# Hybrid decoder step on eight cores: the 31-tap convolution as four-tap matmuls on shifted copies, x stored from the feed-forward's region, a new order of steps

## The chip, the cores and the metric

One Trainium2 chip, eight cores that run the same program, each on its own part of the batch (one prompt sequence of 2048 tokens and 16 sample sequences of 8). No core talks to another. The metric is the device time of the slowest core, in microseconds (us).

## What is computed

Two layers. Each has four mixers that share one input projection, an output projection, and a gated feed-forward, with an RMSNorm before and after each half. Cut to what matters here:

```python
for l in range(DEPTH):                                   # 2
    h = rmsnorm(x, norm_mix_pre[l])
    (a_b, a_c, a_u, b_p, c_q, c_f, c_i, c_g, d_a, d_g) = jnp.split(h @ w_in[l], 10, axis=-1)
    ...                                                  # mixers A, B, C -> ya, yb, yc
    u = d_a * jax.nn.sigmoid(d_g)
    yd, buf = causal_dwconv(u, s_conf[:, l], conf_dw[l])          # width 31, one filter per channel
    yd = jax.nn.silu(layernorm(yd + conf_b[l], conf_ln_g[l], conf_ln_b[l]))
    mix = jnp.concatenate([ya, yb, yc, yd], axis=-1) @ w_out[l]
    x = x + rmsnorm(mix, norm_mix_post[l])
    h = rmsnorm(x, norm_ffn_pre[l])
    ff = (jax.nn.silu(h @ w_gate[l]) * (h @ w_up[l])) @ w_down[l]
    x = x + rmsnorm(ff, norm_ffn_post[l])
```

The model width is 1024, each mixer has 256 channels, the feed-forward 2816. Mixer C (HGRN2) is a chunked recurrence with a matrix state.

## The kernel before

Features lie on partitions, tokens along the free dimension. A core's tokens are cut into four tiles of 544 columns (512 of the prompt, 32 of the samples). With two layers that makes eight tile passes, g = 0 to 7; g // 4 is the layer. The program runs iterations i = 0 to 9. In iteration i the mixers of pass i are interleaved with the feed-forward of pass i-1, and with the tail of pass i-2 (its last norm and residual add). Every engine walks the same list of steps in its own merge order: `PLACES` (L187) holds for each engine and iteration one character per feed-forward step, the number of mixer steps to put before it. `schedule` (L236) builds the order from it. The feed-forward steps are 22 pairs g, u (gate and up, 16 matmuls each) and 16 half steps d (down, 22 matmuls each).

Weights: GpSimd's queue streams all of them from HBM as float32, cast to bfloat16 on the way, in units of 128x1024, into nine slots `WR`. A slot is loaded again when TensorE has used its unit. They are not kept on chip: each pass reads them all again.

x: two buffers `XB` (one for even passes, one for odd). SyncE's queue loads x of pass i into `XB[i % 2]` and stores the result of pass i-2 from there (`load_x`, `store_x`, L1258). ScalarE squares x for the norm (`sq`), TensorE sums the squares (`stats1`), VectorE makes H, and the input projections follow. In the tail VectorE's step `r4` adds the normed feed-forward into XB in place. `store_x(i-2)` waits for each of the eight pieces, then `load_x(i)` waits for each piece's store to have landed. ScalarE takes its steps in order: `sq` of pass i stands between the `g` steps of pass i-1, whose result in PSUM it must also fetch (TMPF).

The 31-tap convolution (mixer D) of the prompt's 512 columns: for each of two channel blocks c, 31 matmuls of a 128x128 diagonal matrix `DIAG[:, c, k]` with the columns k to k+511 of `UDp`, all summed in one PSUM bank (`cv`, L546, cut into parts of 10, 10 and 11 by `CONV_PARTS`). `DIAG` is built by VectorE once per layer, in passes 0 and 4 (`diag`, L901: 62 multiplications of the identity with a filter tap). VectorE computes the samples' convolution itself. The steps around it: `da` and `da2` write the convolution's input, `pa` and `pb` do the pooling of mixer B, `bw` multiplies its result, `cq` and `cf` are projections of mixer C, `ln1` the layer norm's sums, `v`, `ca`, `cb` the recurrence (chunks 0 to 4), `hn` its norm, `wo` the output projection. The buffers of the mixers (Z, UDp, SIG and others) lie in `FFR`, the region that holds the feed-forward's result `FF` later.

In a middle iteration TensorE's order runs (G, U, D are the feed-forward's, with their numbers):

```
stats4 G0 U0 ... G6 U6 G7 stats1 U7 G8 U8 G9 U9 ac0 au0 ... da1 G11 cv00 bw0 U11 cq0 cv01 G12 bw1 cv02 cf0 cv10 cq1 cv11 cf1 cv12
U12 ln1 G13 U13 G14 U14 G15 U15 gg0 gg1 G16 U16 v0 v1 v2 ca0 G17 ca1 U17 cb0 ca2 cb1 G18 ca3 U18 cb2 ca4 G19 cb3 U19 cb4 G20 hn
U20 G21 U21 wo0 ... wo6 D00 wo7 D01 stats2 D10 ... D40 stats3 D41 ... D71
```

## Time and profile before

| what | us |
|---|---|
| median of 3 runs | 1936.38 (1935.94 to 2028.54) |
| the profiled execution | 1934.49 |
| its span on the slowest core (core 3) | 1932.9 |
| spans of all cores | 1913.6 to 1932.9 |

The span runs from the first to the last instruction of the slowest core; 1.6 us of the execution lie outside it. The longest of the three runs, 2028.54, was disturbed and is not compared. In the rows further on, PE is TensorE, PEld its weight loads, DVE VectorE, ACT ScalarE, POOL GpSimd and SPq SyncE's instruction queue. L90 is the helper through which every matmul goes, so groups are told apart by the tiles they read and write.

### The profile page before, as it was taken

Reading aid. Unit: us, or ns where it says so; the run is one execution under the profiler, and the core shown is the slowest. Engines: PE = TensorE matmul, PEld = TensorE weight load, DVE = VectorE, ACT = ScalarE, POOL = GpSimd, SP = SyncE. Lnnn points to the kernel's source line nnn. Section 1 sums busy time; section 2 is a strip of 40 time slices with the busy share of each in tenths; the row PEclk is TensorE's granted clock in tenths of the full one; section 3 lists DMA queues with packets and bytes.
Section 4 is the critical chain, followed back from the end, with each engine's and each line's share of the span. In section 5 each row is a group of like instructions: output and inputs, shape, how many; then the busy total and the mean of one; then the engine's idle time right before and its main releaser. Section 6 shows DMA issues by size and latency. Waiting matters only on the chain.

```text
span 1932.9 us, 37137 instructions; the slowest of 8 cores (1913.6 to 1932.9 us)
## 1 busy us (share of the span) xinstructions
PE 1724.0 (89%) x14048; PEld 1353.0 (70%) x14048; DVE 856.5 (44%) x1911; ACT 789.7 (41%) x1203; POOL 409.4 (21%) x774
## 2 busy tenths in 40 slices
PE   4867999969999699996998969999799979999996
PEld 2544777858678577885766857787577857778885
DVE  5545543336434365352742625534356334543412
ACT  2444364332644226532263323553245423644211
POOL 2101222212122121221211211122112222112220
PEclk9967999989999899998998989999899999999998
DMA  9424977898669997898865987689866898767995
GB/s 193 72 45 67 130 106 105 123 195 129 93 97 136 189 138 106 114 150 169 132 89 73 156 166 106 94 116 166 160 99 103 120 185 140 118 106 119 182 143 107
DMA packets 134956, 243.40 MB, mean 126 GB/s; under 512 B 16256, under 2 KB 25600, under 8 KB 134784
## 3 DMA queue, kind: packets, MB, share of 16 engines
q0 software_dynamic: 110880, 197.38, 71.0%
q1 hardware_dynamic: 23904, 43.66, 7.3%
q8 instruction: 116, 1.90, 0.4%
q14 instruction: 56, 0.46, 0.1%
HBM read 416.62 MB, written 21.69 MB: 227 GB/s over the span
## 4 chain that ended last, share of the span: by engine, by line
PE 73%; ACT 8%; DVE 8%; DMA 6%; issue 4%; SPq 1%; DVEq 0%; ACTq 0%; POOLq 0%
PE pf L90 40%; PE pm L90 32%; ACT L96 4%; DMA XB<-x 3%; DMA XB<-xT 2%; DVE NTMP L107 2%; DVE XB L99 2%; ACT TMPF L96 1%; ACT MR L96 1%; DVE ACTB L99 1%; DVE FFR L99 1%; ACT SQM L96 1%; SPq L126 1%; ACT FFR L96 1%; ACT RSTM L96 1%
## 5 line engine op out<-in xcount | busy, mean ns | idle before, releaser
L90 PE MATMUL pf<-HF,WR 128*128 128x272 bf16 x5632 | 699.2, 284 | 110.6 <-ACT TMPF L96 109.9
L90 PEld LDWEIGHTS pf<-HF,WR 128*128 128x128 bf16 x5632 | 553.4, 99 | 235.2 <-issue 121.8
L90 PE MATMUL pf<-ACTB,WR 128*128 128x272 bf16 x2816 | 331.4, 279 | 0.0
L99 DVE TENSOR_TENSOR ACTB<-pf,TMPF 128x544 bf16<-128x544 f32 x176 | 127.3, 723 | 436.1 <-PE pf L90 282.2
L90 PEld LDWEIGHTS pf<-ACTB,WR 128*128 128x128 bf16 x2816 | 275.3, 98 | 50.8 <-issue 0.2
L90 PE MATMUL pm<-H,WR 128*128 128x272 bf16 x2304 | 284.6, 282 | 23.4 <-DVE MIX L99 5.9
L90 PEld LDWEIGHTS pm<-H,WR 128*128 128x128 bf16 x2304 | 225.8, 99 | 78.8 <-issue 33.8
L96 ACT ACT_TABLE_LOAD x146 | 187.3, 1283 | 135.0 <-PE pm L90 85.1
L96 ACT ACTIVATE TMPF<-pf 128x544 f32<-128x544 f32 x176 | 109.7, 623 | 257.6 <-PE pf L90 233.6
L96 ACT ACTIVATE MR<-pm 128x544 f32<-128x544 f32 (+4 forms) x184 | 93.9, 524 | 226.9 <-PE pm L90 226.7
L126 POOL DMA_DIRECT2D WR<-w_up_u x176 | 94.9, 539 | 408.0 <-PE pf L90 293.8
L126 POOL DMA_DIRECT2D WR<-w_down_u x192 | 101.7, 539 | 274.9 <-PE pf L90 211.2
L126 POOL DMA_DIRECT2D WR<-w_gate_u x176 | 93.9, 534 | 309.1 <-PE pf L90 204.5
L96 ACT ACTIVATE SQM<-XB 128x544 bf16<-128x544 f32 x128 | 81.4, 654 | 160.2 <-DMA XB<-x 78.6
L126 POOL DMA_DIRECT2D WR<-w_in_u x160 | 84.5, 531 | 284.5 <-PE pm L90 154.1
L90 PE MATMUL pm<-MIX,WR 128*128 128x272 bf16 x1024 | 126.4, 285 | 8.5 <-DMA WR<-w_out_u 5.7
L107 DVE SCALAR_TENSOR_TENSOR NTMP<-MR,PAR,RSTM 128x544 f32<-128x544 f32 x64 | 49.9, 779 | 173.9 <-ACT RSTM L96 173.9
L90 PEld LDWEIGHTS pm<-MIX,WR 128*128 128x128 bf16 x1024 | 101.6, 100 | 31.2 <-issue 10.7
L90 PE MATMUL pm<-FFR,DIAG 128*128 128x512 bf16 x496 | 116.8, 383 | 2.1 <-DVE FFR L99 2.1
L99 DVE TENSOR_TENSOR XB<-XB,NTMP 128x544 f32<-128x544 f32 x128 | 92.8, 725 | 13.7 <-DVE NTMP L107 0.5
L96 ACT ACTIVATE FFR<-pf 128x544 f32<-128x544 f32 x64 | 39.9, 623 | 143.8 <-PE pf L90 143.8
L90 PE MATMUL pm<-SQM,ONEB 128*128 128x272 bf16 x448 | 65.5, 293 | 26.0 <-ACT SQM L96 25.0
(114 smaller groups left out, 1344.8 us busy)
## 6 DMA issues: line engine op xcount, KB each, us to landing
WR<-w_gate_u POOLq DMA_DIRECT2D x176, 256.0 KB, 6.3
WR<-w_up_u POOLq DMA_DIRECT2D x176, 256.0 KB, 6.0
WR<-w_in_u POOLq DMA_DIRECT2D x160, 256.0 KB, 5.3
WR<-w_down_u POOLq DMA_DIRECT2D x128, 256.0 KB, 5.9
WR<-w_out_u POOLq DMA_DIRECT2D x64, 256.0 KB, 4.4
WR<-w_down_u POOLq DMA_DIRECT2D x64, 192.0 KB, 6.9
XB<-xT SPq DMA_DIRECT2D x32, 272.0 KB, 14.6
x<-XB SPq DMA_DIRECT2D x32, 272.0 KB, 10.3
```

Of the source, the lines that this page charges most:

```text
L90: return Ins(self.h and self.h.matmul(out, lhsT=lhsT, rhs=rhs, start=start, stop=stop))
L96: return Ins(self.h and self.h.activation(out=out, in_=in_, func=func, **kw))
L99: return Ins(self.h and self.h.tensor_tensor(out=out, in0=in0, in1=in1, op=op))
L107: return Ins(self.h and self.h.scalar_tensor_tensor(out=out, in0=in0, scalar=scalar, in1=in1, op0=op0, op1=op1))
L126: return Ins(self.h and self.h.dma_start(out=out, in_=in_))
```

## The change

- **Convolution.** `UDX` holds, for each channel block c and each group b of 32 channels, four copies of the input, shifted by 0 to 3 columns, on four groups of 32 partitions. One matmul with K = 128 rows (4 taps x 32 channels) and 32 output columns then does four taps of 32 channels. For each c there are 8 rounds q of 4 matmuls (b = 0 to 3), each of 512 columns, which write the PSUM partitions 32b to 32b+31 of one bank. `cv` is one step without parts and has moved behind `cf0` and `cq1`.
- **The copies** are made by SyncE's queue: per pass and c 16 DMAs of 32 partitions x 540 bfloat16 (34.6 KB) from SBUF to SBUF (`spread_ud`), after `da` has written `UDp` and the last pass's `cv` has read `UDX`.
- **The filters.** `DIAG` and its 124 multiplications go. `DWX` (128 x 2048 bfloat16) is made by one multiplication per layer (`dw`). A memset of `UDX` is added at the start. PAR and CST grow by 128 and 32 columns.
- **x.** `r4` writes its sum to `FF` and the store reads it there. SyncE waits for the add of piece k, loads the next x into that piece of `XB` at once, then stores piece k. Loads of layer 1 wait for the store of the same pass of layer 0. The first users of the region (`ac0`, `au0`) wait for all eight stores; the last feed-forward's results wait for the stores too.
- **Banks.** `cv` uses banks 2 and 3 (before 0 and 1), `cq` and `cf` bank 0 (before 2).
- **Orders.** `PLACES` is new for all three engines. All middle iterations now have nearly the same rows. TensorE's in a middle iteration:

```
G0 stats4 U0 ... G8 U8 G9 stats1 U9 G10 U10 G11 U11 ac0 au0 ... da1 bw0 G13 cq0 U13 G14 U14 G15 bw1 cf0 cv0 cq1 cv1 cf1
U15 G16 ln1 U16 gg0 gg1 G17 U17 G18 U18 G19 U19 G20 v0 v1 v2 ca0 ca1 cb0 ca2 cb1 ca3 cb2 ca4 cb3 U20 G21 cb4 U21 hn
D00 D01 wo0 ... wo7 D10 stats2 D11 ... D41 stats3 D50 ... D71
```

ScalarE's `sq` steps stand behind G5, G6, G7 and G8 (before behind G3 to G6); VectorE's `r4` steps behind U0 to U3 (before: two ahead of U0, the last two behind U2).

```diff
-    st += [("cv", g, 0, 0), ("bw", g, 0), ("cq", g, 0), ("cv", g, 0, 1), ("bw", g, 1), ("cv", g, 0, 2), ("cf", g, 0)]
-    st += [("cv", g, 1, 0), ("cq", g, 1), ("cv", g, 1, 1), ("zb", g, 0), ("cf", g, 1), ("cv", g, 1, 2)]
+    st += [("bw", g, 0), ("cq", g, 0), ("bw", g, 1), ("cf", g, 0), ("cv", g, 0), ("cq", g, 1), ("cv", g, 1), ("zb", g, 0), ("cf", g, 1)]
...
-        "0d0000000000000005000055a22bc00020062121220071a0000005000000",
+        "0d000000000000000005000055b100090c2000000c02208a000000500000",
...
-            def cv(g, c, part):
-                lo, hi = CONV_PARTS[part]
-                if lo == 0:
-                    mbank.take(pe, ("Dc", g, c), c, 1, act_done, ("z", g, c))
-                    pe.wait_ge(dve_done, ("diag", g // NTILE, c))
-                    pe.wait_ge(dve_done, ("ud", g, c))
-                f = mbank.of(("Dc", g, c))
-                for kk in range(lo, hi):
-                    mm = pe.matmul(f, DIAG[:, c, kk, :], UDp[:, c, kk:kk + 512], kk == 0, kk == 30)
-                if hi == 31:
-                    mm.then_inc(pe_done, ("Dc", g, c))
+            def cv(g, c):
+                f = mbank.take(pe, ("Dc", g, c), 2 + c, 1, act_done, ("z", g, c))
+                pe.wait_ge(dve_done, ("dw", g // NTILE))
+                pe.wait_ge(udx_in[c], ("udx", g))
+                for q in range(8):
+                    for b in range(4):
+                        mm = pe.matmul(f[32 * b:32 * b + 32], DWX[:, (c * 4 + b) * 8 + q, :], UDX[:, c, b, 4 * q:4 * q + 512], q == 0, q == 7)
+                mm.then_inc(pe_done, ("Dc", g, c))
...
-            def diag(g, c, q):
+            def dw(g):
                 l = g // NTILE
                 if l == 1:
-                    dve.wait_ge(pe_done, ("Dc", 3, c))
-                dve.wait_ge(id_in, "id")
-                for kk in range(4 * q, min(4 * q + 4, 31)):
-                    dve.ts(DIAG[:, c, kk, :], IDB, pc(P_DW + (l * 2 + c) * 31 + kk), ALU.mult).then_inc(
-                        dve_done, *([("diag", l, c)] if kk == 30 else []))
+                    dve.wait_ge(pe_done, ("Dc", 3, 1))
+                dve.tt(DWX[:], CST[:, C_I4:C_I4 + 32].unsqueeze(1).broadcast_to([128, 64, 32]),
+                       PAR[:, P_DX + 64 * l:P_DX + 64 * l + 64].unsqueeze(2).broadcast_to([128, 64, 32]), ALU.mult).then_inc(
+                           dve_done, ("dw", l))
...
-            def load_x(g):
-                for k in range(8):
-                    if g >= 2:
-                        sp.wait_ge(x_out[g % 2][k], ("x", g - 2))
-                    src = xT if g < NTILE else x1_d
-                    sp.dma(XB[g % 2][:, k], src[:, g % NTILE, k, :]).then_inc(x_in[g % 2][k], ("x", g))
-
-            def store_x(g):
+            def load_x(g, k):
+                src = xT if g < NTILE else x1_d
+                if g >= NTILE:
+                    sp.wait_ge(x_out[k], ("x", g - NTILE))
+                sp.dma(XB[g % 2][:, k], src[:, g % NTILE, k, :]).then_inc(x_in[g % 2][k], ("x", g))
+
+            def store_x(g, k):
                 dst = x1_d if g < NTILE else yT
-                for k in range(8):
-                    sp.wait_ge(dve_done, ("x4", g, k))
-                    sp.dma(dst[:, g % NTILE, k, :], XB[g % 2][:, k]).then_inc(x_out[g % 2][k], ("x", g))
+                sp.dma(dst[:, g % NTILE, k, :], FF[:, k]).then_inc(x_out[k], ("x", g))
+
+            def spread_ud(g, c):
+                sp.wait_ge(dve_done, ("udp", g, c))
+                if g == 0:
+                    sp.wait_ge(dve_done, "udx0")
+                else:
+                    sp.wait_ge(pe_done, ("Dc", g - 1, c))
+                for s in range(4):
+                    n = 540 if s < 3 else 539
+                    for b in range(4):
+                        sp.dma(UDX[32 * s:32 * s + 32, c, b, 0:n], UDp[32 * b:32 * b + 32, c, s:s + n]).then_inc(udx_in[c], ("udx", g))
...
                 if i >= 2:
-                    store_x(i - 2)
+                    for k in range(8):
+                        sp.wait_ge(dve_done, ("x4", i - 2, k))
+                        if i < 2 * NTILE:
+                            load_x(i, k)
+                        store_x(i - 2, k)
...
+                for c in range(2):
+                    spread_ud(i, c)
```

## Rows read from the trace of the kernel before

**Rows 1.** The page: busy us, share of the span and instructions of each engine.
```profile
PE 1724.0 (89%) x14048; PEld 1353.0 (70%) x14048; DVE 856.5 (44%) x1911; ACT 789.7 (41%) x1203; POOL 409.4 (21%) x774
```

**Rows 2.** Chain of work that ended last (start us, us, what): passes 2, 4, 5, 6, 7.
```profile
408.03 16.58 DMA XB<-xT
...
871.42 16.53 DMA XB<-x
...
1110.46 17.02 DMA XB<-x
...
1349.06 15.77 DMA XB<-x
...
1579.15 16.16 DMA XB<-x
```

**Rows 3.** Timeline of TensorE, iterations 7 and 8 (start us, us, what [idle before <-releaser]).
```profile
1596.81 10.87 PE L90 MATMUL pf<-HF,WR 128*128 128x272 bf16 x80 [15.44 <-ACT TMPF L96]
1607.52 2.02 PE L90 MATMUL pm<-SQM,ONEB 128*128 128x272 bf16 x16
...
1647.62 2.33 PE L90 MATMUL pm<-FFR,DIAG 128*128 128x512 bf16 x10
1649.78 0.39 PE L90 MATMUL pm<-MR,PWB 128*128 128x272 bf16 x2
...
1797.52 74.29 PE L90 MATMUL pf<-HF,WR 128*128 128x272 bf16 x640 [0.40 <-ACT TMPF L96]
```

**Rows 4.** Timeline of TensorE, iteration 7: the recurrence (cb0), then a feed-forward step.
```profile
1701.29 0.25 PE L90 MATMUL pm<-AT,V 128*64 128x128 bf16 x2
1701.47 0.23 PE L90 MATMUL pm<-MR,SBD 128*128 128x128 bf16 x1
1701.63 0.25 PE L90 MATMUL pm<-AT,V 128*64 128x128 bf16 x2
...
1701.97 0.25 PE L90 MATMUL pm<-V,KTOK 128*64 128x64 bf16 x4
1702.15 3.69 PE L90 MATMUL pf<-HF,WR 128*128 128x272 bf16 x16
```

**Rows 5.** Groups by shape: weight loads of 32 columns (count, busy us, mean ns).
```profile
L90 PEld LDWEIGHTS pm<-WR,H 128*32 128x32 bf16 x64 | 5.5, 96 | 2.3 <-issue 1.7
```

**Rows 6.** Timeline of VectorE, pass 0: the filters of both blocks.
```profile
28.58 5.12 DVE L103 TENSOR_SCALAR DIAG<-IDOB,PAR 128x128 bf16<-128x128 bf16 x31
...
43.87 5.13 DVE L103 TENSOR_SCALAR DIAG<-IDOB,PAR 128x128 bf16<-128x128 bf16 x31
```

**Rows 7.** Timeline of SyncE's queue, iteration 7: x, and a small output.
```profile
1565.14 13.18 SPq L126 DMA_DIRECT2D yT<-XB  x8
1578.41 11.66 SPq L126 DMA_DIRECT2D XB<-x  x8
...
1657.63 0.42 SPq L126 DMA_DIRECT2D conf_pT<-UDT  x1
```

**Rows 8.** Landing: x loads issued from 1586 to 1590.5 us, then conf_pT's two DMAs.
```profile
DMA to landing us min/median/max: 11.1/11.9/12.7
...
DMA to landing us min/median/max: 4.1/4.2/4.3
```

**Rows 9.** Stretches: us, busy of PE, PEld, DVE, ACT, POOL, clock, DMA share, GB/s.
```profile
1583.00:1588.00 5.00, 0.00 (x0) 0.00 (x0) 0.00 (x0) 0.00 (x0) 0.00 (x0) 0.81 1.09 219
...
1840.00:1860.00 20.00, 20.00 (x175) 16.89 (x174) 3.62 (x5) 3.74 (x6) 5.80 (x11) 1.00 0.97 155
```

**Rows 10.** Timeline of TensorE, pass 0, no feed-forward between: ca0, ca1, end of cb3.
```profile
113.21 0.28 PE L93 MATMUL pm<-IDOB,MR 128*128 128x128 bf16 x2
...
114.53 0.28 PE L93 MATMUL pm<-IDOB,MR 128*128 128x128 bf16 x2
...
125.54 0.32 PE L90 MATMUL pm<-V,KTOK 128*64 128x64 bf16 x4
```

**Rows 11.** Timeline of TensorE, iteration 4: a wait for weights.
```profile
1056.49 5.80 PE L90 MATMUL pm<-MIX,WR 128*128 128x272 bf16 x32 [5.66 <-DMA WR<-w_out_u]
```

More of the change, by code:

```diff
@@ L26 @@
 C_IW = 740
-NCST = 742
+C_I4 = 742
+NCST = 774
 P_G1, P_G2, P_G3, P_G4 = 0, 16, 32, 48
@@ L37 @@
 P_DW = 100
-NPAR = 224
+P_DX = 224
+NPAR = 352
 NSLOT = 9
@@ L157, in mixer_steps @@
     if g % NTILE == 0:
-        diag = [("diag", g, c, q) for c in range(2) for q in range(8)]
-        a = a[:2] + diag[:8] + a[2:8] + diag[8:] + a[8:]
+        a = a[:2] + [("dw", g)] + a[2:]
     st += a
-    st += [("cv", g, 0, 0), ("bw", g, 0), ("cq", g, 0), ("cv", g, 0, 1), ("bw", g, 1), ("cv", g, 0, 2), ("cf", g, 0)]
-    st += [("cv", g, 1, 0), ("cq", g, 1), ("cv", g, 1, 1), ("zb", g, 0), ("cf", g, 1), ("cv", g, 1, 2)]
+    st += [("bw", g, 0), ("cq", g, 0), ("bw", g, 1), ("cf", g, 0), ("cv", g, 0), ("cq", g, 1), ("cv", g, 1), ("zb", g, 0), ("cf", g, 1)]
     st += [("p1a", g), ("zb", g, 1), ("ln1", g), ("p1b", g, 0), ("p1b", g, 1), ("ln2", g), ("p1c", g, 0), ("p1c", g, 1), ("ln3", g),
@@ L361, in build_program @@
         NTMP = [sb("NTMP%d" % i, [128, W], F32) for i in range(2)]
-        DIAG = sb("DIAG", [128, 2, 31, 128], BF16)
+        DWX = sb("DWX", [128, 64, 32], BF16)
+        UDX = sb("UDX", [128, 2, 4, 540], BF16)
         CST = sb("CST", [128, NCST], F32)
@@ L459, in build_program @@
         x_in = [[Tally("x_in%d_%d" % (b_, k), 16) for k in range(8)] for b_ in range(2)]
-        x_out = [[Tally("x_out%d_%d" % (b_, k), 16) for k in range(8)] for b_ in range(2)]
+        x_out = [Tally("x_out%d" % k, 16) for k in range(8)]
         sa_in, sb_in, sd_in = Tally("sa_in", 16), Tally("sb_in", 16), Tally("sd_in", 16)
@@ L466, in build_program @@
         hp_out = Tally("hp_out", 16)
-        outs = [t for b_ in x_out for t in b_] + hs_out + [cpa_out, cpb_out, cpd_out, csa_out, csb_out, csd_out, hp_out]
+        udx_in = [Tally("udx_in%d" % c, 16) for c in range(2)]
+        outs = x_out + hs_out + [cpa_out, cpb_out, cpd_out, csa_out, csb_out, csd_out, hp_out]
         tallies = [pe_done, act_done, dve_done] + w_in_slot + [cst_in, par_in, pw_in, id_in, sa_in, sb_in, sd_in]
-        tallies += [t for b_ in x_in for t in b_] + sh_in + outs
+        tallies += [t for b_ in x_in for t in b_] + sh_in + udx_in + outs
         mbank, fbank = Banks(PM), Banks(PF)
@@ L754, in dg, with cv @@
                 act.act(halves(SIG[:]), ps_all(mbank.of(("Dg", g, c))), AF.Sigmoid).then_inc(act_done, ("sig", g, c))
-            def cv(g, c, part):
-                if part < 2:
-                    return
+            def cv(g, c):
                 act.wait_ge(pe_done, ("Dc", g, c))
@@ L918, in au @@
                 t, f = g % NTILE, mbank.of(("Au", g, c))
-                if g >= 2:
-                    dve.wait_ge(dve_done, ("x4", g - 2, 7))
+                if g >= 2 and c == 0:
+                    for k in range(8):
+                        dve.wait_ge(x_out[k], ("x", g - 2))
                 if t == 0:
@@ L1201, in hm, with add_norm @@
                     dve.tt(MIX[:, 4 + p], NTMP[p][:], SG[:, p], ALU.mult).then_inc(dve_done, ("mixC", g, p))
-            def add_norm(g, k, src, gcol, R, x):
+            def add_norm(g, k, src, gcol, R, out, x):
                 nt = ntmp(k % 2, (x, g, k))
                 dve.stt(nt, src, pc(gcol), R, ALU.mult, ALU.mult).then_inc(dve_done, ("nt", x, g, k))
-                X = XB[g % 2][:, k]
                 dve.wait_ge(dve_done, ("nt", x, g, k))
-                dve.tt(X, X, nt, ALU.add).then_inc(dve_done, (x, g, k))
+                dve.tt(out, XB[g % 2][:, k], nt, ALU.add).then_inc(dve_done, (x, g, k))
             def r2(g, k):
@@ L1237, in vector @@
             dve.memset(AT[:].rearrange("p a b c -> p (a b c)"), 0.0).then_inc(dve_done)
+            dve.memset(UDX[:].rearrange("p a b c -> p (a b c)"), 0.0).then_inc(dve_done, "udx0")
             dve.memset(S0BD[:].rearrange("p a b c -> p (a b c)"), 0.0).then_inc(dve_done)
@@ L1276, in sync @@
             sp.dma(PAR[:], par_d).then_inc(par_in, "par")
-            load_x(0)
+            for k in range(8):
+                load_x(0, k)
             sp.dma(CST[:], cst_d).then_inc(cst_in, "cst")
@@ L1280, in sync @@
             sp.wait_ge(dve_done, ("H", 0, 7))
-            load_x(1)
+            for k in range(8):
+                load_x(1, k)
             for i in range(2 * NTILE + 2):
@@ L1284, in sync @@
                 if i >= 2:
-                    store_x(i - 2)
+                    for k in range(8):
+                        sp.wait_ge(dve_done, ("x4", i - 2, k))
+                        if i < 2 * NTILE:
+                            load_x(i, k)
+                        store_x(i - 2, k)
                 if i >= 2 * NTILE:
```

60 lines of the change are left out of this document (32 added, 28 removed).

## The prediction

> **What bounds the kernel now.** I read the page first: TensorE is busy 89% of the span, no other engine over 44% [rows 1]. So the question is where TensorE itself works and where it stands still. The timeline of TensorE answers it for one iteration. In iteration 7 it stands once for long, 15.44 us, just before x is squared, and the 80 matmuls after it take 10.87 us [rows 3]. The long undisturbed run of 640 matmuls in 74.29 us [rows 3] gives 0.116 us for one, 1.86 us for a feed-forward step of 16, so those 80 should take 9.3: the fall of the clock in the stall (0.81 granted between 1583 and 1588 us [rows 9]) costs 1.6 us more. The chain of waits names the cause, a load of XB of 16 to 17 us, in each of the six iterations 2 to 7 [rows 2]: ScalarE stands at `sq`, the feed-forward's results wait behind it in PSUM. The rest of an iteration is matmuls back to back, the convolution among them. Iterations last 230 us (1579.15 - 1349.06), but iterations 4 and 5 last 239.0 and 238.6 [rows 2].
>
> **The convolution.** Ten of its matmuls take 1649.78 - 1647.62 = 2.16 us [rows 3], 0.216 each, so 31 take 6.7 and both blocks 13.4 us a pass. The new form issues 32 a block. Everything hangs on whether the four with different output columns run side by side. No row has 32-column outputs with 512 columns streamed. The nearest are pairs of 64-column outputs in `cb`: two AT,V matmuls of 128 columns hold TensorE for 0.18 us (1701.29 to 1701.47), one full-width matmul of as many columns for 0.16 (1701.47 to 1701.63) [rows 4]. A second one in series would cost another 128 columns, 128/512 of 0.216, or 0.05 us; it costs 0.02, and the pair's 0.25 us in all is hardly more than the single 0.23. So they overlap. I take a round of four at 0.22, a block at 8 x 0.22 = 1.8 and a pass at 3.5: 9.9 us saved. Bounds: in series 32 x 0.216 = 6.9 a block, 0.4 lost a pass; the other end is the 9.9. In seven passes this lies on TensorE's path: 69 us. In pass 0 nothing but the mixers runs, and `bw1` now comes before the convolution and would wait for VectorE's pooling, which the convolution covered; I count 7.5. Sum 77.
>
> **The filters.** 31 multiplications in 5.12 us and 31 in 5.13 [rows 6] go from pass 0, where VectorE holds TensorE up. In their place is one multiplication of 2048 columns; from 128 columns in 0.165 us upwards I bound it between 1 and 3 us and take 2.2. Saved 8 us. The memset of UDX lies in VectorE's idle time before H. In pass 4 the same work sits in one of the long iterations.
>
> **x.** What is late is not the load's own time but the DMA engines' work. From 1565.14 the queue issues eight stores, then eight loads up to 1590.07, the last landing up to 12.7 us later, so at about 1602.5 [rows 7, 8]: 16 pieces of 278.5 KB (4.46 MB) in 37 us, with the DMA share at 1.09 in the middle [rows 9]. Both kinds together moved 219 GB/s there; weights alone, TensorE at full pace, 155 [rows 9], and at that pace it uses 262 KB each 1.86 us, 141 GB/s. I estimate that x gets half of the 219, 110 GB/s. Now loads and stores alternate from the first add on, so the last load is the 15th piece: 15 x 0.2785 / 0.110 = 38 us after the first issue, about 40 with the first one's latency, and `stats1` can start at 41.3. Before, it started 1607.52 - 1565.14 = 42.4 after the first issue [rows 3, 7]. But the new order puts four more feed-forward steps (7.4 us) ahead of it, and starts the tail 1.9 us later, behind G0. So the same work ends at 49.8 before and 43.3 now: 6.5 us a pass, 39 for six. The stall doesn't go: it moves to `sq2`, `sq3` and `stats1`. Bounds: nothing (x as late as before), and all of 15.4 + 1.6 = 17. The stores' landing, for which `ac0` now waits, comes 2.5 us after the last load, and H and the feed-forward steps ahead of `ac0` cover it by some 8 us; without them it would add those 2.5.
>
> **The copies.** SyncE's queue gets 32 more DMAs a pass, 1.1 MB. Nothing of x is queued behind them, only the states' output and the next iteration's. One of a few rows is issued in 0.42 us [rows 7] and lands in 4.2 [rows 8], so 16 take 7 us, and 11 with the landing. UDp of block 0 is ready some 5 us before `da1` ends (three projections less a product), so its copies are there at +6. Block 1's queue behind them and land at +13. `cv0` stands seven steps of 1.86 behind `da1`, at +13, `cv1` at +17. Both are covered, in steady iterations by 4 us; 0, and at twice the issue time 5 us a pass. In pass 0 the wait of `bw1` covers them.
>
> **The new orders.** The even rows end what made iterations 4 and 5 long, 17.4 us over twice 230: a wait of 5.66 for weights behind a `down` step cut in two by `wo` steps [rows 11], VectorE's filters, and a tail placed differently. I take 14, bounds 6 and 17. Against that, the chunks `ca0` to `cb3` now stand without feed-forward between them. Pass 0 shows this bare: 125.86 - 113.21 = 12.6 us [rows 10], while their own work is four times 1.32 (ca, 114.53 - 113.21) and 0.86 (cb, 1702.15 - 1701.29) and a half, 9.2 [rows 4, 10]. 3.4 us of waits come, 1.7 go that a feed-forward step had there (3.69 us for 16 matmuls [rows 4]). With shorter cover for ScalarE's chain of Ln, Exp and Silu I add 1.8: 3.5 us a pass, 21 for six, bounds 0 and 8 a pass.
>
> **Sum.** 1932.9 - 77 - 8 - 39 - 14 + 21 = 1816 us of span. With 1.6 outside it the execution is 1817.5; the median is 1.9 over the profiled execution (1936.4 against 1934.5), so 1819.
>
> **Rivals.** (a) x is hidden wholly. For it: eight loads follow their adds at once, and SyncE no longer waits for stores. Against: the saturated DMA share. Then 10.5 us more a pass, 63: 1756. Chance 0.12. (b) Weight loads are not hidden behind the four-tap matmuls: each round bears one, 0.096 us [rows 5], so 8 x 2 x 0.096 = 1.5 us a pass, 12 in all: 1831. Against it: four V,KTOK matmuls with their loads pass in 0.18 us [rows 4]. Chance 0.12. The Trainium skill, "TensorE: Matmul & The Clock Gate", under "The mechanism" in Part 3, says that weight loads overlap matmuls in flight only where the row group differs, and here all rows are used; by that rule this case would hold. (c) x is as late as before, or the mixers' chain of ScalarE and VectorE, robbed of its cover, waits 8 us more: 39 more, 1858. For it: the mixers lose four feed-forward steps and 9.9 us of convolution as cover. Chance 0.14. (d) The change doesn't do what it says: the four matmuls run in series. Then 80 us more: 1899. Against it the pairs. Chance 0.08. (e) The copies are late and TensorE waits for them at each `cv`. Up to 4 us nothing is seen; each us beyond costs 7 or 8 in all. At 14 us a pass the gain is gone, from 19 the kernel is over 2% slower (1975): 32 issues of 1 us, or partitions in groups of 32 that use few DMA engines at a time. For it: no row copies within SBUF. Chance 0.05, most of it short of that.
>
> **Chances and range.** Forecast 0.49, rivals 0.51. A measurement of this kernel can tell about 2% from no change, so faster is below 1898. The forecast and (a) to (c) lie there, 0.87; (d) and the milder part of (e) lie within 2%, 0.10; slower 0.03. The range goes from (a), 1756, past (c) to 1870: it leaves out (d) and (e), 0.13, and some of the tails.
>
> **What would show it.** Right: the group of matmuls from UDX with a round's four starts together and a block in 1.8 us; the long idle of TensorE before `stats1` still there, 10 to 12 us, ended by an XB load; mixers' idle of a few tenths each; iterations of about 218 us, all alike; `cv` with no wait for UDX. Wrong: starts 0.2 us apart (d) or rounds of 0.31 (b); no XB piece in the chain (a); UDX in the chain (e); weights in the chain, which I have only inside the x term.

## The result and the profile after

| what | before | after |
|---|---|---|
| median, us | 1936.16 | 1886.51 (four executions, 1878.13 to 1970.88) |
| the profiled span, slowest core, us | 1932.9 | 1887.5 |
| median of the cores' spans, dies 0 and 1, us | 1931.8 and 1928.2 | 1875.7 and 1872.1 |

The ratio of the times is 0.9727, 95% interval 0.9703 to 0.975: 2.7% faster, 50 us, where 117 were forecast (1819, range 1756 to 1870). In some executions of most kernels the cores of one die ran at a lower granted clock and took longer (1970.88 us here); these are left out of every ratio, and where they move a median the other times stand beside it. The page of the changed kernel, busy us by engine, which answers to [rows 1]:

```profile
PE 1679.8 (89%) x14064; PEld 1329.3 (70%) x14064; DVE 841.7 (45%) x1790; ACT 783.8 (42%) x1200; POOL 409.3 (22%) x774
```

TensorE lost 44 us of busy time. The waits of TensorE, after (waiting engine and tile, releaser: us in total, times, longest), show where the rest stands:

```profile
PE pf L92 <- ACT TMPF L98: 65.5, 47, 7.8
PE pm L92 <- ACT SQM L98: 50.8, 24, 6.3
PE pm L92 <- ACT MR L98: 17.2, 11, 9.1
PE pm L92 <- DMA UDX<-FFR: 16.7, 7, 3.9
```

The first two are x. ScalarE stands at `sq` for an `XB` load, and both the squares and the feed-forward results behind them are late. They were 109.9 + 25.0 us before and are 116.3 now. The wait for UDX is new.

Each pass on every core's TensorE timeline can be cut into three stretches: A from the first `ac0` matmul to V, B from V to the first `wo`, C from `wo` to the next `ac0`. This table has medians over the cores and then over passes 2 to 7, worked out from those timelines in us:

```
kernel                        A      B      C     A+B+C
before                       74.8   34.0  122.2   231.0
forecast (see below)         74.1   29.6  114.3   218.0
after                        76.3   31.4  119.6   227.3
after, old path of x         76.4   31.6  117.1   225.1
after, one shift copied      73.8   31.4  118.8   224.0
after, convolution in rows   78.4   30.8  118.0   227.2
loads of x first             80.5   31.4  103.8   215.7
  and split waits            80.2   31.4  103.8   215.4
    and cv1 later            76.6   31.7  103.6   211.9
    and four steps back      75.5   36.8  103.7   216.0
```

The forecast row is the prediction's terms put into the stretches. For that the feed-forward steps of each stretch have to be counted, and here the order shown for the kernel before misleads: it is iteration 5's, one of the two long ones. Counted in the trace, passes 2, 3, 6 and 7 had 13 steps of 16 matmuls in A, 9 in B and 22 in C, 17 of them ahead of `stats1`; pass 5 had 14, 10 and 20, 15 of them ahead of `stats1`. In pass 7 of the kernel before (stretch in A and in B: us, busy of PE with matmuls on `HF` and their number, clock, DMA share, GB/s), and at the start of its feed-forward (G0, then `stats4`, as in the new order):

```profile
1619.50:1694.00 74.50, 25.48 (x208) 1.00 0.79 120
1694.50:1728.30 33.80, 19.30 (x144) 0.95 0.58 93
```

```profile
1556.56 2.02 PE L90 MATMUL pf<-HF,WR 128*128 128x272 bf16 x16
1558.41 2.02 PE L90 MATMUL pm<-SQF,ONEB 128*128 128x272 bf16 x16
```

The changed kernel has 17, 3 and 24 in each of the passes 3 to 7. So A gets four steps (7.4 us), minus 9.9 of convolution, plus 1.8 of new waits. B loses six steps and gets two `down` steps (6.1 less), plus 1.7. C gets two steps, loses the two `down` steps (1.4 less), minus 6.5 for x. Each stretch came out longer than that: A by 2.2, B by 1.8, C by 5.3 us, 9.3 us a pass. The changed kernel's two `cv` blocks, TensorE's timeline of iteration 6:

```profile
1386.47 2.02 PE L92 MATMUL pm<-H,WR 128*128 128x272 bf16 x16
1388.42 1.91 PE L92 MATMUL pm<-UDX,DWX 128*32 128x512 bf16 x32
1390.85 2.01 PE L92 MATMUL pm<-H,WR 128*128 128x272 bf16 x16 [0.52 <-ACT MR L98]
1395.21 1.91 PE L92 MATMUL pm<-UDX,DWX 128*32 128x512 bf16 x32 [2.35 <-DMA UDX<-FFR]
```

A block of 32 matmuls takes 1.91 us to the end of its last, against 31 x 0.216 = 6.7 before [rows 3]. The convolution itself does just what the prediction said. Block 1 waits 2.35 us for its copies. SyncE's queue in the same iteration (start us, us of issue), x loads and then all copies:

```profile
1290.46 0.33 SPq L128 DMA_DIRECT2D XB<-x  x1
...
1301.77 1.12 SPq L128 DMA_DIRECT2D XB<-x  x1
...
1304.58 5.76 SPq L128 DMA_DIRECT2D XB<-x  x1
...
1370.07 21.32 SPq L128 DMA_DIRECT2D UDX<-FFR  x32
```

32 issues take 21.32 us, 0.67 each, where the prediction took 0.42 from one small output [rows 7]. The seventh and eighth loads of x take 1.12 and 5.76 us to issue: the queue itself backs up. TensorE's timeline and the chain of waits then show what x costs:

```profile
1316.28 5.48 PE L92 MATMUL pf<-HF,WR 128*128 128x272 bf16 x32 [2.23 <-ACT TMPF L98]
1327.29 3.78 PE L92 MATMUL pf<-HF,WR 128*128 128x272 bf16 x16 [5.53 <-ACT TMPF L98]
...
1336.60 0.57 PE L92 MATMUL pm<-SQM,ONEB 128*128 128x272 bf16 x2 [2.77 <-ACT SQM L98]
```

```profile
1304.58 31.14 DMA XB<-x
1335.80 0.67 ACT SQM L98
```

The last load lands 45.2 us after the first issue (forecast 40), and TensorE idles 10.5 us (forecast 10 to 12). The clock is lower around these waits too: the 32 matmuls of the first row take 5.48 us in place of 3.7.

### The profile page after: what moved, and what is told of

It is laid out like the page before. It is cut to its first block, busy times and chain, and to the rows that moved or that the text cites. A ratio compares the mean times of both kernels' runs of the same rounds, so it can differ in the third digit from the quotient of the medians.

```text
span 1887.5 us, 37460 instructions; the slowest of 8 cores (1861.1 to 1887.5 us)
## 1 busy us (share of the span) xinstructions
PE 1679.8 (89%) x14064; PEld 1329.3 (70%) x14064; DVE 841.7 (45%) x1790; ACT 783.8 (42%) x1200; POOL 409.3 (22%) x774
## 4 chain that ended last, share of the span: by engine, by line
PE 62%; DMA 12%; SPq 8%; ACT 7%; DVE 6%; issue 4%; DVEq 0%; ACTq 0%; POOLq 0%
PE pf L92 36%; PE pm L92 25%; SPq L128 8%; DMA XB<-x 6%; DMA XB<-xT 4%; ACT L98 3%; DVE FFR L101 2%; DMA UDX<-FFR 2%; DVE NTMP L109 2%; ACT TMPF L98 1%; ACT SQM L98 1%; ACT MR L98 1%; DVE ACTB L101 1%; PE pm L95 1%; DMA WR<-w_in_u 0%
## 5 line engine op out<-in xcount | busy, mean ns | idle before, releaser
L92 PE MATMUL pf<-HF,WR 128*128 128x272 bf16 x5632 | 711.4, 287 | 65.5 <-ACT TMPF L98 65.5
L92 PEld LDWEIGHTS pf<-HF,WR 128*128 128x128 bf16 x5632 | 562.2, 101 | 198.5 <-issue 80.3
L92 PEld LDWEIGHTS pm<-H,WR 128*128 128x128 bf16 x2304 | 225.5, 99 | 73.8 <-issue 30.2
L92 PE MATMUL pm<-SQM,ONEB 128*128 128x272 bf16 x448 | 71.0, 305 | 53.2 <-ACT SQM L98 50.8
L92 PEld LDWEIGHTS pm<-SQM,ONEB 128*128 128x128 bf16 x448 | 43.1, 102 | 75.2 <-issue 66.6
L128 POOL DMA_DIRECT2D WR<-w_out_u x64 | 33.8, 530 | 250.9 <-PE pf L92 156.6
```

Of the source, the lines that this page charges most:

```text
L92: return Ins(self.h and self.h.matmul(out, lhsT=lhsT, rhs=rhs, start=start, stop=stop))
L128: return Ins(self.h and self.h.dma_start(out=out, in_=in_))
```

## The experiments

**The convolution alone** (before's x path and orders, as far as the copies allow):

```diff
-                    mm = pe.matmul(f, DIAG[:, c, kk, :], UDp[:, c, kk:kk + 512], kk == 0, kk == 30)
+                        mm = pe.matmul(f[32 * b:32 * b + 32], DWX[:, (c * 4 + b) * 8 + q, :], UDX[:, c, b, 4 * q:4 * q + 512], q == 0, q == 7)
```

> The kernel before with the new convolution alone: UDX and its 32 copies a pass, DWX in place of DIAG, each block's cv in the place of its third part; x, banks and orders stay as before. Theory A (four taps run side by side, the copies come late): 9.6 us less TensorE work a pass; block 0's copies are wanted 9.5 us and block 1's 17 us after da1, and with 0.66 us an issue they land at about 11 and 21, so 5 us come back as waits for UDX. With the filters (8 us in pass 0, some in pass 4) 1885 us, range 1875 to 1900. Theory B (the mixers' chain on ScalarE and VectorE sets the pace, TensorE's saving turns into waits for them): 1920 or more, with UDX waits small.

Measured 1922.44 us, ratio 0.9932 (0.9909 to 0.9955). B is right. Passes 0 and 1 gain 18.5 us (the first `wo` of pass 1 starts at 304.1, before at 322.6, medians of the cores), but in passes 2 to 7 A takes 75.0 us, before 74.8. TensorE's timeline in pass 6 of this kernel shows why:

```profile
1414.24 0.39 PE L92 MATMUL pm<-MR,PWB 128*128 128x272 bf16 x2 [1.03 <-DVE MR L109]
1414.57 1.91 PE L92 MATMUL pm<-UDX,DWX 128*32 128x512 bf16 x32
...
1420.74 3.43 PE L92 MATMUL pm<-H,WR 128*128 128x272 bf16 x16 [2.31 <-ACT MR L98]
1426.43 2.01 PE L92 MATMUL pm<-H,WR 128*128 128x272 bf16 x16 [2.25 <-ACT MR L98]
```

The long convolution had been the cover for VectorE's pooling and for ScalarE, which must read a bank before the next projection may have it. These waits, and a projection of 3.43 us in place of 2.01 at the lower clock behind them, take back the 9.9 us: TensorE's idle time in A goes from 1.6 to 8.4 us a pass and the granted clock over A from 1.00 to 0.96 (medians).

**The path of x alone** on the kernel before (the guard for the last iterations is left out of this and the next edits):

```diff
-                    store_x(i - 2)
+                    for k in range(8):
+                        sp.wait_ge(dve_done, ("x4", i - 2, k))
+                        load_x(i, k)
+                        store_x(i - 2, k)
```

> The kernel before with the new x path alone: r4 writes to FF, the store reads FF, piece k is loaded right after its add, then stored; orders and convolution as before. Theory A (the last load is bound by the bytes ahead of it, half of some 215 GB/s, and lands 42 to 45 us after the first issue, where the old path had it at 37): stats1 starts no sooner than before, 0 to 3 us gained or lost a pass, 1920 to 1945 us. Theory B (my sum: the path itself saves 6.5 us a pass): 1895 us. Theory C (loads no longer wait for stores, so most of the 15 us stall goes): 1850 us.

Measured 1929.17 us, ratio 0.9961 (0.9939 to 0.9982): A, 0.4%. C goes from 122.2 to 120.4 us, so with the orders before the new path gained 1.9 us a pass.

**The changed kernel with the old path of x** (add in place in `XB`, eight stores, then eight loads that wait for them):

```diff
-                    for k in range(8):
-                        sp.wait_ge(dve_done, ("x4", i - 2, k))
-                        load_x(i, k)
-                        store_x(i - 2, k)
+                    store_x(i - 2)
...
+                    load_x(i)
```

> The changed kernel with the old x path: r4 adds in XB, stores from XB, each load waits for its piece's store; the new orders stay. Theory A (what gained on x is the order, four feed-forward steps more ahead of stats1, not the path): 1875 to 1892 us, no difference to the changed kernel that 2% can tell, with one long stall at sq0 in place of three. Theory B (the path is what gained): six passes times 6.5 us or more slower, 1925 us.

Measured 1892.02 us in the median, but 1865.83 and 1871.03 us in the two executions that the ratio rests on: 0.9658 (0.9619 to 0.9697). The changed kernel's is 0.9727 and its interval lies wholly above, so A is right and too timid: the old path is the faster one here. C is 117.1 us, 2.5 less than with the new path. Without any gain on x the new orders alone would make C 122.2 - 1.4 = 120.8 us. So with the old path x gains 3.8 us, which is what the two more feed-forward steps ahead of `stats1` cover (3.7), and the new path as it stands takes 2.5 of it back.

**Copies of one shift only** (the convolution's input lacks three of its four shifts, so twelve of sixteen copies a block are left out):

```diff
-                for s in range(4):
+                for s in range(1):
```

> The changed kernel, but SyncE makes only the copies of shift 0 (4 DMAs a block, 12 of 16 left out, so three of four taps read stale columns). Theory A (TensorE waits for the copies because SyncE issues one in about 0.66 us and lands it 5 us later): the wait for UDX, 16.7 us in all, is gone, 1868 to 1873 us. Theory B (the wait only takes the place of one for ScalarE or VectorE): 1882 to 1887 us, with the idle time under other names.

Measured 1868.57 us, ratio 0.964 (0.9598 to 0.9682). A is right: A is 73.8, 2.5 less, and no wait for UDX is left. The copies as they are made cost 18 us.

**The convolution with its loops swapped:**

```diff
-                for q in range(8):
-                    for b in range(4):
+                for b in range(4):
+                    for q in range(8):
```

> Edit: the changed kernel with the two loops of the convolution's matmuls swapped, so that the eight matmuls of one group of 32 output columns follow each other and no two neighbours have different output columns. The same 32 matmuls a block, the same data. Theory A (four neighbours with different output columns run side by side, which is where a block's 1.91 us come from): a block takes 32 x 0.216 = 6.9 us, 5 us more, so a pass 10 us and the kernel about 75 us more, 1960 us; it eats the whole gain. Theory B (a matmul with 32 output columns is short by itself, whatever its neighbours): a block still takes 1.9 us and the kernel 1887 us.

Measured 1900.66 us, ratio 0.9796 (0.9765 to 0.9827). TensorE's timeline of this kernel:

```profile
1402.86 4.54 PE L92 MATMUL pm<-UDX,DWX 128*32 128x512 bf16 x32
...
1409.38 4.53 PE L92 MATMUL pm<-UDX,DWX 128*32 128x512 bf16 x32
```

Neither theory holds as stated. The order matters, 4.54 against 1.91 us a block, so neighbours with different columns do run side by side, and a matmul of 32 columns does not by itself take 1.91 / 32 = 0.06 us. But 32 in a row would take 6.9 us. The two blocks take 5.2 us more a pass where 10 were expected, and most of that is hidden: the wait for UDX falls from 2.1 to 0.3 us a pass, and A + B + C is 227.2 us against 227.3. By the first `wo` of pass 1 the kernel is 7.9 us behind (311.5 against 303.6).

The single starts in the first block show where the 4.54 us come from. The first four come singly, some 0.22 us apart (from 1402.859 on); from the fifth (1403.733) on they come in pairs, the two of a pair 6 to 17 ns apart and the pairs again some 0.22 us; the last four are single. Starts with a slightly longer record (390 ns against 379) stand at 1402.859, 1403.739, 1404.619 and 1405.499, 0.88 us apart. That fits four chains of eight matmuls at 0.216 us each, where the next chain of 32 columns starts beside the fifth matmul of the one before: 3 x 0.88 + 8 x 0.216 = 4.4 us to the end of the last round. The records do not name the output columns, so this is a reading of the times. By it, matmuls that write the same columns never overlap, and those that write different columns do.

**The loads of x first**, then the stores:

```diff
+                    for k in range(8):
+                        sp.wait_ge(dve_done, ("x4", i - 2, k))
+                        load_x(i, k)
                     for k in range(8):
                         sp.wait_ge(dve_done, ("x4", i - 2, k))
-                        load_x(i, k)
                         store_x(i - 2, k)
```

> Edit: the changed kernel, SyncE issues the eight loads of x first, each after its add, and then the eight stores; nothing else moves. Theory A (x gets about 110 GB/s of the DMA engines beside the weights, whatever the order, so a piece of 278.5 KB counts 2.5 us): the last load is then the 8th piece and not the 15th and lands some 25 us after the first issue in place of 45; the 10.5 us of TensorE's idle time before the squares' sums go to under 4. But the last store lands no sooner, at about +45, and the first copy into the region waits for all eight stores: up to 8 us of wait appear there. Together 2 to 5 us a pass less, 1855 to 1875 us. Theory B (a load's time is its own latency behind the weights in a full queue, not the number of pieces ahead of it): the last load is as late, 1887 us, no change.

Measured 1828.71 us, ratio 0.9413 (0.936 to 0.9466), 58 us less than the changed kernel. B falls, and A was too timid. C falls by 15.8 us, not by 6 to 10: TensorE's idle time in C goes from 11.6 to 0.9 us, and the clock over C from 0.96 to 1.00 (medians). At 103.8 us C is 17.0 below the 120.8 that it would have with no gain on x, all that the prediction's bound allowed (15.4 + 1.6 = 17). Against that A grows by 4.2 us. The first copy into the region waits for the stores, 3.5 to 6.8 us of ScalarE's time in 41 of the 48 passes 2 to 7 of all cores, as here in pass 6 of core 6:

```profile
1302.98 0.62 ACT L98 ACTIVATE FFR<-pm 128x544 f32<-128x544 f32 x1 [5.43 <-DMA yT<-FFR]
```

TensorE feels only about 0.4 us of that. In A it also waits 1.2 us a pass for weights of the input projections (none before) and 3.0 for UDX in place of 2.1 (means over cores and passes). Why these two grow was not tried.

**And the waits for the stores split** by the piece that is overwritten:

```diff
-                    for k in range(8):
-                        act.wait_ge(x_out[k], ("x", g - 2))
+                    act.wait_ge(x_out[0], ("x", g - 2))
...
-                    for k in range(8):
+                    for k in (1, 2, 3):
                         dve.wait_ge(x_out[k], ("x", g - 2))
```

> Edit: as with the loads first, and the waits for the stores are split: the first copy into the region waits for the store of the piece that it overwrites (0), the product behind it for pieces 1 to 3, the steps after it for 4 to 7, each where its piece is written. Theory A (the pieces' order is what counts): the wait in front of the region's first copy goes too, since piece 0 is stored by about +28 us; 7 to 9 us a pass less than the changed kernel, 1830 to 1845 us. Theory B (x is as late in any order): 1887 us. If the stall goes and the kernel gains under 3 us a pass, the weights' own transfers take it back, and the feed-forward waits for weights.

Measured 1814.75 us, ratio 0.9357 (0.9326 to 0.9388), better than 1830 to 1845. A, B and C are those of the kernel with the loads first within 0.3 us, so the splitting did nothing for TensorE in the typical pass, though ScalarE's waits for the stores are all gone. Most of the 14 us between the two lies in the slowest core: with the loads first alone it was 11.5 to 15.1 us above the median of its die in three executions of four, with the split 4.5 to 5.2. The fourth had 3.7 and took 1811.90 us, so the split's own worth is not shown. The queue, the landing of these eight loads, and TensorE's waits:

```profile
1243.79 12.90 SPq L128 DMA_DIRECT2D XB<-x  x8
1256.73 7.21 SPq L128 DMA_DIRECT2D yT<-FFR  x8
```

```profile
DMA to landing us min/median/max: 7.5/10.1/12.9
```

```profile
PE pm L92 <- ACT SQM L98: 26.1, 19, 6.7
PE pm L92 <- DMA UDX<-FFR: 22.1, 7, 4.9
PE pm L92 <- ACT MR L98: 17.1, 12, 8.5
PE pf L92 <- ACT TMPF L98: 16.2, 33, 1.4
```

The last load is issued 12.6 us after the first and lands by 25.5, against 45.2. The loads go out as fast as their adds are done. Waits on ScalarE's TMPF and SQM fall from 116.3 to 42.3 us, and no wait for TMPF is longer than 1.4 us. The stores land 14.9 to 26.6 us after their issue, and neither ScalarE nor VectorE waits for one.

**Fewer, larger copies, by way of DRAM:**

```diff
+                sp.dma(udd[c, :, 0:542], UDp[:, c, :]).then_inc(udd_in[c], ("udd", g))
...
-                    for b in range(4):
-                        sp.dma(UDX[32 * s:32 * s + 32, c, b, 0:n], UDp[32 * b:32 * b + 32, c, s:s + n])...
+                    sp.dma(UDX[32 * s:32 * s + 32, c, :, 0:n], udd[c].rearrange("(b p) n -> p b n", b=4)[:, :, s:s + n])...
```

> Edit: in the changed kernel the 16 small copies of a block from UDp into UDX become one DMA of 138 KB into a buffer in DRAM and four loads of 138 KB from it: 10 issues a pass in place of 32. The same contents. Theory A (the 0.66 us that an issue takes, 32 times, is what makes the second block's copies late, 2.35 us a pass, and it delays everything behind it on SyncE): the wait for UDX goes, 2 us a pass, as with the copies of one shift alone, 1870 us. Theory B (the way through DRAM has two latencies in a row beside the weights, 8 to 12 us, and the loads of block 1 land later than now): the wait for UDX stays or grows by up to 4 us a pass, 1887 to 1915 us.

Measured 1927.5 us in the median, but 1910.18 and 1911.24 us in the two executions that the ratio rests on, in B's range: 0.9852 (0.9821 to 0.9883). B is right: on core 3 TensorE waits 36.2 us for UDX in place of 16.7. In pass 6 block 1's way in takes 10.1 us to land and its loads, issued behind that, 6.0 to 7.2. Two latencies in a row cost more than 22 issues save.

**Extra matmuls in the recurrence.** In the changed kernel TensorE's timeline from `ca0` of iteration 6 reads, and the stretches (us, busy of PE, PEld, DVE, ACT, POOL, clock, DMA share, GB/s) stand below it:

```profile
1428.72 0.28 PE L95 MATMUL pm<-IDOB,MR 128*128 128x128 bf16 x2
...
1433.04 1.48 PE L92 MATMUL pm<-MR 64*64 64x64 bf16 x8
...
1441.68 5.93 PE L92 MATMUL pf<-HF,WR 128*128 128x272 bf16 x32
```

```profile
1428.00:1432.00 4.00, 4.00 (x34) 2.65 (x31) 1.90 (x8) 1.53 (x4) 1.05 (x2) 1.00 0.33 48
1432.00:1436.00 4.00, 3.25 (x25) 1.83 (x24) 2.43 (x11) 1.15 (x3) 0.00 (x0) 0.53 0.69 105
1436.00:1440.00 4.00, 3.50 (x26) 1.96 (x26) 2.70 (x11) 0.89 (x3) 0.00 (x0) 0.50 0.00 0
1440.00:1444.00 4.00, 3.55 (x21) 2.25 (x22) 3.16 (x9) 0.64 (x2) 0.00 (x0) 0.50 0.03 6
1444.00:1448.00 4.00, 4.00 (x32) 2.84 (x30) 1.22 (x3) 0.24 (x1) 0.53 (x1) 0.76 0.19 8
```

The granted clock falls from 1.00 to 0.50 (from 2.4 to 1.2 GHz) 3 to 4 us into the recurrence and is back only near 1446 us, and two feed-forward steps behind it take 5.93 in place of 3.7 us. The edit:

```diff
+                if step[0] in ("ca", "cb") and ...:
+                    for r in range(4):
+                        pe.matmul(PF[:, bank * 512:bank * 512 + 272], ONEB[:], H[:, 0, 0:272], True, True)
```

> Edit: in the changed kernel, four extra matmuls of 272 columns with no use (into the bank that the next feed-forward step overwrites) stand behind each chunk step ca1 to cb3 of the recurrence in passes 2 to 7: 32 a pass, 3.7 us at the full clock. Theory A (the granted clock falls in the recurrence because TensorE has little to do there, and the feed-forward steps behind it pay): the clock stays at 1.00, the two feed-forward steps behind it take 3.7 us in place of 5.9, the waits of 0.4 us at each chunk are filled; 3.7 us more work cost nothing or bring 1 to 2 us a pass, 1875 to 1890 us. Theory B (the fall comes from elsewhere, the extra work is just extra): the clock still falls and a pass takes 2 to 5 us more, 1900 to 1915 us.

Measured 1892.93 us, ratio 0.9792 (0.977 to 0.9814), between both. B is of two kinds: of the 48 passes 2 to 7 of all cores 19 take 30.2 or 30.3 us, 2 take 32.6, and 27 take 36.1 to 37.8. Without the extra work all 48 take 30.5 to 32.0. One pass of each kind on core 0, the first 8 us of the recurrence in pass 5 (`ca0` at 1188.29) and in pass 6 (`ca0` at 1408.02):

```profile
1188.00:1192.00 4.00, 4.00 (x33) 2.48 (x30) 1.92 (x8) 1.09 (x4) 1.06 (x2) 1.00 0.42 62
1192.00:1196.00 4.00, 4.00 (x39) 2.62 (x37) 2.37 (x10) 1.15 (x3) 0.00 (x0) 1.00 0.45 82
```

```profile
1408.00:1412.00 4.00, 4.00 (x33) 2.58 (x34) 1.92 (x8) 1.02 (x3) 1.06 (x2) 0.98 0.49 71
1412.00:1416.00 4.00, 4.00 (x24) 2.31 (x24) 2.41 (x9) 0.77 (x2) 0.00 (x0) 0.50 0.33 61
```

In both TensorE runs the same steps without a gap before the clock falls in the second, so idle time between the chunks isn't what decides. What does is open.

**Twice as many:**

```diff
-                    for r in range(4):
+                    for r in range(8):
```

> Edit: as with four extra matmuls behind each chunk step of the recurrence, but eight: 64 a pass, 7.4 us at the full clock. With four, a pass of a core took from V to the first output projection either 30.3 us, the clock at 1.00, or 36.2 us, the clock at 0.50, some half of the passes each, against 31.5 us without. Theory A (it is how much TensorE is given to multiply between the small chunk matmuls that decides): the clock now stays up in nearly all passes, 34.0 us each, 1900 to 1905 us. Theory B (TensorE's load doesn't decide, the passes fall into two kinds by chance): still half and half, 34 or 43 us, 1920 to 1940 us.

Measured 1903.96 us, ratio 0.9816 (0.976 to 0.9872), in A's range, and the direction is A's: more work between the chunks holds the clock more often. But "nearly all passes" it is not. 18 passes take 33.8 us (clock 1.00 over B), 21 take 35.1 or 35.2 (0.95), and 9 take 37.7 to 40.3 (0.79 to 0.86). A pass at 33.8 with 7.4 us of extra work, and one at 30.3 with 3.7, leave 26.4 and 26.6 us for the rest. The changed kernel takes 31.4. So I estimate that its recurrence gives 5 us a pass to waits and to the clock.

**Four feed-forward steps moved back into the recurrence** from ahead of V:

```diff
-        G17 U17 G18 U18 G19 U19 G20 v0 v1 v2 ca0 ca1 cb0 ca2 cb1 ca3 cb2 ca4 cb3 U20 G21 cb4
+        G17 U17 G18 v0 v1 v2 ca0 ca1 cb0 U18 ca2 cb1 G19 ca3 U19 cb2 ca4 G20 cb3 U20 G21 cb4
```

> Edit: the changed kernel with four feed-forward steps moved from between the gates' projections and the V projection into the recurrence (behind cb0, cb1, ca3 and ca4), in passes 2 to 7, on all three engines' orders; nothing else. Theory A (the recurrence without feed-forward costs 1.7 us of waits and about 4.3 us by the clock a pass; the four steps were not needed as cover ahead of V, where VectorE's chain ends 7 us before it is read): 4 to 5 us a pass less, 1858 to 1865 us. Theory B (ScalarE's and VectorE's chain of Ln, Exp and products needs those steps as cover): the waits only move to the first chunk, 1880 to 1890 us.

> Edit: as the one before, on the kernel with the loads of x first and the split waits (1815 us). Theory A: x no longer holds TensorE up there, so the gain of the moved steps adds in full, 1785 to 1795 us. Theory B (TensorE at full pace then wants weights sooner than they land, beside the stores of x): the gain turns up as waits for WR, 1805 to 1815 us.

Measured 1888.05 (ratio 0.9769, 0.9743 to 0.9794) and 1821.4 us (0.9417, 0.9391 to 0.9442), no gain in either. B of the first is right, though the wait is ahead of V and not at the first chunk. Of the second neither theory holds: 1821 us lies above both, and its waits for weights are hardly longer (10.6 us for `w_in_u` against 9.4). The second kernel's timeline of TensorE:

```profile
1361.68 6.55 PE L92 MATMUL pm<-WR,H 128*128 128x256 bf16 x40 [4.97 <-ACT MR L98]
...
1371.67 3.07 PE L92 MATMUL pf<-HF,WR 128*128 128x272 bf16 x16
```

V now waits 4.97 us for ScalarE, which reads the gates only at the end of its chain; the clock falls in that wait, and V takes 6.55 in place of 4.63 us. B without the four steps' 7.4 us is 29.4, 2.0 better than 31.4, with the clock over B at 0.92 in place of 0.79 (medians), but A falls by 4.7 where 7.4 us of work left it.

**The second block's convolution later**, once with the moved steps and once without:

```diff
-    ... ("cv", g, 0), ("cq", g, 1), ("cv", g, 1), ("zb", g, 0), ("cf", g, 1)]
+    ... ("cv", g, 0), ("cq", g, 1), ("zb", g, 0), ("cf", g, 1), ("cv", g, 1)]
```

> Edit: as the one before, and the second block's convolution stands behind the last forget-gate projection with one feed-forward step ahead of that, 3.7 us later than now. Theory A (the second block's copies are late by the 0.66 us that each of 32 issues takes, 2.4 to 3.8 us a pass, and TensorE waits for nothing else there): the wait for UDX goes, 3 us a pass, 1768 to 1778 us. Theory B (what follows on ScalarE and VectorE is then late by as much, the log-gate chain and the norm of the convolution): no change, 1785 to 1795 us.

> Edit: on the kernel with the loads first and the split waits (1815 us), only the second block's convolution behind the last forget-gate projection, with one feed-forward step ahead of that; the recurrence stays as in the changed kernel. Theory A (the copies' lateness is a cost of its own, 3 us a pass on TensorE, and the four steps moved into the recurrence brought nothing): 1795 to 1803 us, as good as or better than with the moved steps (1808 us). Theory B (both moves belong together, since the steps moved into the recurrence give the second block's chain its time): 1808 to 1820 us.

Measured 1807.7 (ratio 0.9356, 0.9335 to 0.9378) and 1797.81 us (0.9269, 0.9215 to 0.9322). Neither kernel has a wait for UDX on its slowest core, and in the latter A falls by 3.6. There theory A is right: the lateness of the copies is a cost by itself. The first misses the range of both its theories, since they counted on a gain of the moved steps that did not come; against 1821.4 it gains 14 us, where its theory A gave that wait 17. The kernel with `cv1` later beats both given ones: it is 7.3% faster than before and its median lies 89 us under the changed one's.

## Why the prediction was wrong

**Right.** Four matmuls side by side, weight loads hidden, the filters' 31 + 31 multiplications gone, UDX's wait named as a rival. The rule of the Trainium skill ("TensorE: Matmul & The Clock Gate", "The mechanism" in Part 3) that weight loads overlap only where the row group differs would have made a block 0.77 us longer; the trace disagrees, since 1.91 us is eight rounds of 0.216 and the end of the last. Pass 0 gained 12.9 us up to V (105.9 to 93.0), where 7.5 + 8 = 15.5 were counted: 2.6 less. The 14 for iterations 4 and 5 held: they took 238.5 and 236.9 us beside 230.4 to 231.4 for the others, and take 228.3 and 225.9 beside 225.8 to 227.4 (medians of the cores), which is 13.

**The copies cost 0: a failed step, 15 us.** "One of a few rows is issued in 0.42 us [rows 7] and lands in 4.2 [rows 8], so 16 take 7 us." 32 in a row take 0.67 each, and the second block's are there 21 us and a landing after the start, not 13. The text had "at twice the issue time 5 us a pass"; at 1.6 times it is 2.5, by A of the run with one shift, 15 in passes 2 to 7 and 18 in all.

**The recurrence, +1.7: a failed step, 11 us.** B is 1.8 us above the forecast, 3.5 above what the moved steps alone make of it. The first half of the term was right: 3.4 of waits were counted from pass 0, and idle time grew by 1.2 us and the chunks' own small matmuls take some 2.2 us more, since they now run at the lower clock, as they did in pass 0 too. What failed is "1.7 go that a feed-forward step had there". The row of 3.69 us for 16 matmuls [rows 4] was the lower clock, and that did not go with the step. It falls at the same place in both kernels, some 3.5 us behind the start of `ca0` (1698.65 before, 1428.72 after). Before, with feed-forward among the chunks, it was back within 4 us:

```profile
1698.00:1702.00 4.00, 4.00 (x35) 2.62 (x33) 1.92 (x8) 1.46 (x4) 1.05 (x2) 1.00 0.15 20
1702.00:1706.00 4.00, 4.00 (x24) 2.71 (x23) 1.45 (x5) 0.38 (x1) 0.00 (x0) 0.57 0.72 125
1706.00:1710.00 4.00, 4.00 (x37) 2.99 (x36) 3.04 (x10) 0.77 (x2) 0.53 (x1) 1.00 0.45 66
```

In the changed kernel it stays down for some 13.7 us, an estimate from the rows 1432 to 1448 above, over the chunks and then over the steps behind them, 5.93 us in place of 3.7. Two experiments bear this out: the same recurrence at the full clock leaves 26.5 us where the changed kernel takes 31.4, and with four steps moved back the clock over B rises.

**x, -6.5 a pass: the largest failed step, 32 us.** C came out 5.3 us above the forecast: x gained 1.2 us a pass. The stall of 10.5 us is where it was said to be, in three parts, and TensorE's idle time in C did fall, from 16.0 to 11.6 us, but the lower clock around three waits costs some 2 us more than around one. Two readings under the term were wrong. "Four more feed-forward steps (7.4 us) ahead of it, and starts the tail 1.9 us later" holds against iteration 5 alone. Against the iteration that its rows come from it is two steps, 3.7 us, and the tail starts no later: SyncE's first issue is 8.6 us behind the start of G0 in both kernels (1565.14 - 1556.56, 1290.46 - 1281.82). By the prediction's own sum that leaves 42.4 + 3.7 - 41.3 = 4.8 us and not 6.5. And the last load landed 45.2 us after the first issue and not 40. The first and the last load's landing, and what the two queues moved from the first issue to the last landing (packets, MB, share of the engines; q0 has the weights, q1 SyncE's transfers):

```profile
DMA to landing us min/median/max: 8.8/8.8/8.8
DMA to landing us min/median/max: 31.1/31.1/31.1
```

```profile
q0 software_dynamic: 2656, 4.83, 67.9%
q1 hardware_dynamic: 2388, 4.62, 36.2%
```

The rate was sized right: from the first landing on a piece lands each 2.60 us, 0.2785 / 2.60 = 107 GB/s where 110 were taken. The latency was not: the first piece takes 8.8 us, and the forecast gave it 2. With the old path the same orders do 2.5 us better, and there the last load lands 38.5 us after the first issue. So the alternation of load and store, from which the sooner landing was worked out, cost more than it brought under these orders, and the two steps of cover brought all that x gained. The prediction saw that the DMA engines' work is what is late and that the last load's place in the queue counts, and still took the 15th place for given; the 8th would have been free to ask for. The Trainium skill ("DMA: Bandwidth & Descriptors", "Queues, rings and completion order") says that each DMA engine serves its queues in turn, a packet at a time; the 4.62 of 9.45 MB above agree with it.

**The rest.** Apart from the copies A has 1.5 us a pass of waits and the like where 1.8 was taken, so that term was sized right, 2 us to the good. And in the profiled execution the slowest core is 12 us above the median of its die (1887.5 against 1875.7), where it was 1 before. That difference, 11 us, is in good part chance: in two further executions of the changed kernel it is 6.6 and 7.2 us, and in eighteen of the kernel before 1.8 to 10.4. With the loads first and the waits split it is 4.5 to 5.2, so some of it may be x's, which is not shown.

That makes 3 (pass 0) + 15 (the copies in passes 2 to 7) + 11 (the recurrence) + 32 (x) - 2 + 11 (the slowest core) = 70 us, against the 71.5 by which the span was missed (1887.5 against 1816). The terms are differences of medians against the forecast for each stretch, not single causes taken out one by one, so that they add up this well is partly luck.

## What to carry to other kernels

When an operation on the critical path gets shorter, list what its length had covered; here the convolution alone brought nothing in six passes. When a transfer is late in a saturated set of DMA engines, count the pieces ahead of the last one that is awaited and put those that nobody waits for behind it: 58 us for four moved lines. An issue time taken from one small DMA is no price for a row of them, and a stretch of small matmuls is to be costed at the clock that its rows show, with the steps behind it. And where iterations differ, the order and the rows that a sum joins have to come from the same one: here that alone was worth 1.7 us a pass in the term for x.

## What was not expected of the hardware

- With four extra matmuls behind each chunk step the granted clock fell to 0.50 although TensorE was busy 4.00 of 4.00 us before and behind the fall, and of 48 equal passes 19 kept 1.00 and others did not (30.3 against 36.2 us).
- A block whose neighbours mostly write the same 32 columns took 4.54 us, less than 32 x 0.216 = 6.9: by its start times the next group of columns begins beside the fifth matmul of the one before.
- The issue of the eighth load of x took 5.76 us when stores stood between the loads, and 0.32 when they stood behind. In the same two kernels the first load landed after 8.8 and 7.5 us.
